# Two Silu quads per table switch, edge corrections on GpSimd, and the width-31 convolution begun one section earlier

**Profiler page.** The page is one execution under the profiler, slowest core; times in us unless marked ns, Lnnn a source line. Parts: engine busy times, 40 slices in busy tenths (PEclk is TensorE's granted clock), DMA queues, the critical chain, the costliest instruction groups (busy, mean ns, idle before and its releaser), DMA issues.

```text
span 2440.7 us, 37502 instructions; the slowest of 8 cores (2425.7 to 2440.7 us)
## 1 busy us (share of the span) xinstructions
PE 2007.1 (82%) x9386; PEld 805.4 (33%) x9560; DVE 1613.7 (66%) x2686; ACT 1604.8 (66%) x2265; POOL 402.3 (16%) x333
## 2 busy tenths in 40 slices
PE   2759879987789878789778988898779887888797
PEld 1315323432224422225333533344223342222333
DVE  1575877479754688644896488757877467854583
ACT  1555668577875789894445467756888578989351
POOL 0001430012200022200230033100321001110022
PEclk9769989999999989899998999999989999899899
DMA  7618997655475333556665542353322431111433
GB/s 187 161 43 187 211 207 169 168 126 131 102 141 186 101 107 97 112 135 186 162 148 154 177 138 88 98 176 107 95 65 93 149 128 61 53 42 62 146 122 112
DMA packets 107051, 313.22 MB, mean 128 GB/s; under 512 B 12320, under 2 KB 13344, under 8 KB 106272
## 3 DMA queue, kind: packets, MB, share of 16 engines
q1 hardware_dynamic: 95904, 261.54, 33.3%
q0 software_dynamic: 10944, 49.29, 14.8%
HBM read 318.64 MB, written 66.06 MB: 158 GB/s over the span
## 4 chain that ended last, share of the span: by engine, by line
PE 41%; DVE 19%; ACT 17%; issue 15%; DMA 6%; SPq 1%; DVEq 1%; ACTq 1%; POOL 0%; POOLq 0%
PE ps L819 8%; PE ps L806 7%; PE ps L677 4%; ACT e L937 4%; ACT L836 4%; PE ps L735 3%; DVE acc L1178 3%; PE ps L666 3%; ACT f L943 3%; ACT sp L952 3%; PE ps L787 3%; DVE G L1220 3%; DVE G L1223 3%; DVE V L1220 3%; DVE V L1223 2%
## 5 line engine op out<-in xcount | busy, mean ns | idle before, releaser
L806 PE MATMUL ps<-hT,W 128*128 128x512 bf16 x2739 | 670.2, 394 | 113.1 <-DVE G L1223 72.5
L806 PEld LDWEIGHTS ps<-hT,W 128*128 128x128 bf16 x2816 | 265.8, 100 | 483.1 <-issue 228.2
L952 ACT ACTIVATE sp<-e 128x1024 f16<-128x1024 bf16 (+2 forms) x320 | 297.3, 929 | 151.1 <-DVE e L1148 147.4
L598 POOL TENSOR_TENSOR actb<-sl,V 128x1024 bf16<-128x1024 f32 x88 | 210.3, 2390 | 1079.7 <-ACT sl L1050 1010.7
L1178 DVE SCALAR_TENSOR_TENSOR acc<-hc,pv,acc 128x512 f32<-128x512 f32 x480 | 382.5, 841 | 0.0
L819 PE MATMUL ps<-actb,W 128*128 128x512 bf16 x1357 | 344.1, 392 | 10.2 <-issue 4.8
L937 ACT ACTIVATE e<-ps 128x1024 bf16<-128x1024 f32 (+2 forms) x320 | 285.6, 892 | 73.9 <-PE ps L719 37.5
L943 ACT ACTIVATE f<-ps 128x1024 bf16<-128x1024 f32 (+2 forms) x320 | 286.2, 894 | 32.3 <-PE ps L735 31.7
L735 PE MATMUL ps<-sp,chs 128*128 128x512 f16 (+3 forms) x640 | 185.4, 374 | 125.5 <-ACT sp L952 124.6
L1148 DVE TENSOR_SCALAR e<-e 128x1024 bf16<-128x1024 bf16 (+2 forms) x320 | 135.0, 422 | 228.9 <-ACT e L937 228.2
L1155 DVE TENSOR_TENSOR f<-e,f 128x1024 bf16<-128x1024 bf16 (+2 forms) x320 | 200.3, 626 | 119.4 <-ACT f L943 117.7
(11 more groups left out here) (108 smaller groups left out, 1984.6 us busy)
## 6 DMA issues: line engine op xcount, KB each, us to landing
W<-wb SPq DMA_DIRECT2D x252, 512.0 KB, 3.7
W<-wb SPq DMA_DIRECT2D x112, 352.0 KB, 3.0
xr<-xs SPq DMA_DIRECT2D x96, 256.0 KB, 4.6
W<-w POOLq DMA_DIRECT2D x36, 512.0 KB, 12.9
xr<-x SPq DMA_DIRECT2D x72, 256.0 KB, 5.1
wb<-W SPq DMA_DIRECT2D x36, 512.0 KB, 10.7
wb<-w POOLq DMA_DIRECT2D x36, 512.0 KB, 7.6
xs<-X SPq DMA_DIRECT2D x32, 256.0 KB, 4.5
```

Of the source, the lines that this page charges most:

```text
L598: e.tensor_tensor(out=actb[:, 2 * qd:2 * qd + 2, :], in0=sl[:, :, :], in1=V2[qd % 2][:, :, :], op=ALU.mult).then_inc(sm["pr"], 1)
L806: ins = e.matmul(ps[:, b, :], lhsT=wt[:, 256 * kk + c:256 * kk + c + 128], rhs=hT2[:, kk, :], start=kk == 0, stop=kk == 7)
L952: e.activation(out=sp[g % 2][:, :, c0:512], in_=ee[g % 3][:, :, c0:512], func=AF.Ln, bias=1.0).then_inc(sm["ln"], 1)
```

**Timings so far.**

- median of 3 runs: 2441.94 us (2440.92 to 2472.34)
- profiled execution: time, span of its slowest core: 2442.2 us, 2440.7 us
- spans of the 8 cores: 2425.7 to 2440.7 us
- PE busy: 2007.1 us (82%)
- DVE busy: 1613.7 us (66%)
- ACT busy: 1604.8 us (66%)
- POOL busy: 402.3 us (16%)
- chain that ended last: PE 41%, DVE 19%, ACT 17%, issue 15%, DMA 6%

**Computes.**

```python
for l in range(2):                               # x: (8, 2048, 1024) float32
    h = rmsnorm(x, g_mix[l])
    a_val, a_gate, b_u, b_v, c_q, c_k, c_v = split(h @ w_in[l])
    y_a = silu(layernorm(causal_dwconv31(a_val * sigmoid(a_gate))))         # 256 channels
    y_b = gelu(b_u) * (W_s @ layernorm(gelu(b_v)) + b)                      # 256, chunks of 128
    y_c = stick_breaking_attention(c_q, c_k, c_v)                           # 8 heads of 64
    x = x + (concat(rms(y_a), rms(y_b), rms(y_c)) * g_out[l]) @ w_out[l]
    h = rmsnorm(x, g_ffn[l])
    gate, val = split(causal_dwconv3(h @ w_up[l]))                          # 2 x 2816 channels
    x = x + (silu(gate) * val) @ w_down[l]
return rmsnorm(x, g_final)
```

**Modification.**

- **Silu.** It runs in place on the gate buffers, two quads one after the other at every eighth "up" step; there are now four gate buffers and three value buffers (two of each and a separate Silu buffer before).
- **Width-3 corrections.** The third VectorE instruction of an "up" step is gone; GpSimd adds the corrections, one instruction for the gates and one for the values of a quad.
- **Width-31 convolution.** Taps 0 to 11 are placed in the section that produces their input. The rest follows in the window: up to 31 within its "up" steps for tiles with 48 or 64 slots, partly in the "dn" steps for the others. For tiles with 48 or 64 slots the chain behind the convolution begins in the "up" steps, and its Silu stands beside the last quad's. The first tile has 17 taps in its own section.
- **Two squares** of that chain (cs, cq) move from ScalarE to GpSimd.
- **Order of "dn" steps.** The first halves of output blocks 0 and 1 come before their second halves.
- **Setup.** The work on the mixing matrices and their bias comes after the first norm, in the first section.

```diff
+DN_ORDER = [(0, 0), (0, 1), (1, 0), (1, 1), (0, 2), (0, 3), (1, 2), (1, 3)] + [(m, p) for m in range(2, 8) for p in range(4)]
+DN_POS = {mp: n + 1 for n, mp in enumerate(DN_ORDER)}
...
+        if o is not None and a is not None:
+            for t in range(3):
+                add("cv", a, t)
+        if a is not None and o is None:
+            add("setup", 0)
+            for t in range(4):
+                add("cv", a, t)
...
+                if a is not None and m in (5, 6, 7):
+                    add("cv", a, m - 2)
...
+                if o is not None and 8 <= k < 14:
+                    add("cv", a, k - 2)
...
-        k_up = (11, 13, 22, 31)[a % 4] if a is not None else 0
         done_s = 0
-        done_k = 0
+        done_k = 12
+        early = a is not None and a % 4 >= 2
+        head = chain(a)[:6] if early else []
+        tail = chain(a)[6:] if early else chain(a) if a is not None else []
+        k_up = 31 if early else 12 + (5, 8)[a % 4] if a is not None else 0
         for u in range(44):
...
-            while a is not None and k_up * (u + 1) // 44 > done_k:
+            while a is not None and done_k < 31 and 12 + (k_up - 12) * (u + 1) // (37 if early else 44) > done_k:
                 add("cv", a, done_k)
                 done_k += 1
-            if u % 4 == 1 and u >= 5:
+            if early and u >= 37 and head:
+                add(*head.pop(0))
+            if u % 8 == 0 and u >= 8:
+                add("gc", i, u // 4 - 2)
+                add("gc", i, u // 4 - 1)
+            if u % 8 == 1 and u >= 9:
+                add("silu", i, u // 4 - 2)
                 add("silu", i, u // 4 - 1)
             if x is not None and 12 <= u < 44 and u % 4 == 3:
                 add("n1q", x, (u - 12) // 4)
...
-        tail = chain(a) if a is not None else []
-        at = 4 if k_up == 31 else 19
-        for q in range(32):
-            m, part = divmod(q, 4)
+        at = 2 if early else 14
+        for n, (m, part) in enumerate(DN_ORDER):
             add("dn", i, m, part)
-            if q == 1:
+            if n == 0:
+                add("gc", i, 10)
+            if n == 1:
                 add("silu", i, 10)
+                if early:
+                    add(*tail.pop(0))
             if part == 3:
...
+                slot_steps(a, ns + n - 28)
+            while a is not None and done_k < 31 and k_up + (31 - k_up) * (n + 1) // 13 > done_k:
                 add("cv", a, done_k)
                 done_k += 1
-            if tail and q >= at:
+            if tail and n >= at:
                 add(*tail.pop(0))
-            if q == 2 and i % 4 < 3:
...
-    k = 0
+    k = 17
     for n in range(18):
         slot_steps(0, n)
         if n < 16:
             add("sb", 0, n)
-            while k < 2 * (n + 1) and k < 31:
+            while k < 17 + n + 1 and k < 31:
                 add("cv", 0, k)
...
-    for k in range(2):
+    for k in range(4):
         G2.append(alloc("G2%d" % k, [128, 2, 512], F32))
+    for k in range(3):
         V2.append(alloc("V2%d" % k, [128, 2, 512], F32))
-    sl = alloc("sl", [128, 2, 512], F32)
     th = alloc("th", [128, 2, 512], F32, at=R)
...
+                elif k == "gc" and i % 4 > 0:
+                    qd = s[2]
+                    n3 = i - i // 4 - 1
+                    both = corr[:, 4 * qd:4 * qd + 4, :].rearrange("p (a b) t -> p b a t", b=2)
+                    e.wait_ge(sm["t2"], 44 * i + 4 * qd + 4)
+                    e.wait_ge(sm["co"], n3 + 1)
+                    e.wait_ge(sm["c2"], n3 + 1)
+                    e.tensor_tensor(out=G2[qd % 4][:, :, 0:2], in0=G2[qd % 4][:, :, 0:2], in1=both[:, 0],
+                                    op=ALU.add).then_inc(sm["gc"], 1)
+                    e.tensor_tensor(out=V2[qd % 3][:, :, 0:2], in0=V2[qd % 3][:, :, 0:2], in1=both[:, 1],
+                                    op=ALU.add).then_inc(sm["vc"], 1)
...
+                    e.wait_ge(sm["t2"], 44 * i + 4 * qd + 4)
+                    if i % 4 > 0:
+                        e.wait_ge(sm["vc"], 11 * (i - i // 4 - 1) + qd + 1)
                     if qd == 0:
                         e.wait_ge(sm["dn"], 32 * i)
-                    e.tensor_tensor(out=actb[:, 2 * qd:2 * qd + 2, :], in0=sl[:, :, :], in1=V2[qd % 2][:, :, :],
+                    e.tensor_tensor(out=actb[:, 2 * qd:2 * qd + 2, :], in0=G2[qd % 4][:, :, :], in1=V2[qd % 3][:, :, :],
                                     op=ALU.mult).then_inc(sm["pr"], 1)
+                elif k == "cs":
+                    e.wait_ge(sm["po"], 8 * i)
+                    for c in range(2):
+                        e.wait_ge(sm["cd"], 2 * i + c + 1)
+                        e.tensor_tensor(out=yT[:, c, :], in0=acc[:, c, :], in1=acc[:, c, :],
+                                        op=ALU.mult).then_inc(sm["cs"], 1)
+                elif k == "cq":
+                    e.wait_ge(sm["mv"], i + 1)
+                    for c in range(2):
+                        e.wait_ge(sm["si"], 2 * i + c + 1)
+                        e.tensor_tensor(out=yT[:, c, :], in0=acc[:, c, :], in1=acc[:, c, :],
+                                        op=ALU.mult).then_inc(sm["cq"], 1)
...
-            for l in range(L):
-                e.wait_ge(sm["wm"], l + 1)
-                for h in range(4):
-                    ins = e.matmul(ps[64 * (h % 2):64 * (h % 2) + 64, l, 128 * (h // 2):128 * (h // 2) + 128],
-                                   lhsT=on1, rhs=wsT[l][:, h, :], start=True, stop=True, skip_group_check=True)
-                ins.then_inc(sm["wr"], 1)
-            e.wait_ge(sm["bb"], 4)
 
             for s in STEPS:
                 k, i = s[0], s[1]
-                if k == "n1m":
+                if k == "setup":
+                    b = BANK["setup", 0]
+                    free(("setup", 0))
+                    for l in range(L):
+                        e.wait_ge(sm["wm"], l + 1)
+                        for h in range(4):
+                            c = 256 * l + 128 * (h // 2)
+                            ins = e.matmul(ps[64 * (h % 2):64 * (h % 2) + 64, b, c:c + 128], lhsT=on1,
...
-                        if m == 0:
+                        if m < 2:
...
+                        dst = G2[qd % 4][:, pr, :]
+                        e.wait_ge(sm["pr"], max(11 * i + max(qd - 3, 0), 0))
+                        if u == 0:
                             e.wait_ge(sm["gl"], 2 * min(i + 2, 8))
                         elif u == 4:
+                            e.wait_ge(sm["vn"], 4 * min(i + 2, 8))
+                        elif u == 8:
                             e.wait_ge(sm["yb"], 2 * min(i + 2, 8))
+                        elif u == 12:
+                            e.wait_ge(sm["ys"], 2 * min(i + 2, 8))
...
+                        dst = V2[qd % 3][:, pr, :]
+                        e.wait_ge(sm["pr"], max(11 * i + max(qd - 2, 0), 0))
+                        if u == 9:
+                            e.wait_ge(sm["mx"], 2 * min(i + 2, 8))
...
-                    e.wait_ge(sm[taps_done(i, 4 * qd + 2)[0]], taps_done(i, 4 * qd + 2)[1])
-                    e.wait_ge(sm["pr"], 11 * i + qd)
-                    if qd == 0:
-                        e.wait_ge(sm["mx"], 2 * min(i + 2, 8))
-                    e.activation(out=sl[:, :, :], in_=G2[qd % 2][:, :, :], func=AF.Silu).then_inc(sm["sl"], 1)
+                    e.wait_ge(sm["t2"], 44 * i + 4 * qd + 3)
+                    if i % 4 > 0:
+                        e.wait_ge(sm["gc"], 11 * (i - i // 4 - 1) + qd + 1)
+                    g2 = G2[qd % 4]
...
+                if k == "setup":
+                    e.wait_ge(sm["mk"], 80)
+                    for l in range(L):
+                        e.tensor_scalar_mul(out=pvt[l][:, PV_CW:PV_CW + 62], in0=pvt[l][:, PV_CW:PV_CW + 62],
+                                            scalar1=0.5).then_inc(sm["hw"], 1)
+                        for h in range(4):
+                            ins = e.tensor_tensor(out=wsT[l][:, h, :], in0=wtmp[:, l, h, :], in1=trm[:, :], op=ALU.mult)
+                        ins.then_inc(sm["wm"], 1)
+                    e.wait_ge(sm["wr"], 1)
+                    b = BANK["setup", 0]
+                    for l in range(L):
+                        for c in range(2):
+                            e.scalar_tensor_tensor(out=bsb[l][:, c, :], in0=ps[:, b, 256 * l + 128 * c:256 * l + 128 * c + 128],
+                                                   scalar=pvt[l][:, PV_SB + c:PV_SB + c + 1], in1=bsb[l][:, c, :],
+                                                   op0=ALU.mult, op1=ALU.add).then_inc(sm["bb"], 1)
+                    e.wait_ge(sm["hw"], 2)
+                    e.wait_ge(sm["bb"], 4)
+                elif k == "n1s":
...
-                    if i % 4 > 0:
-                        if u == 0:
-                            e.wait_ge(sm["co"], i - i // 4)
-                            e.wait_ge(sm["c2"], i - i // 4)
-                        e.wait_ge(sm["t2"], 44 * i + u + 1)
```

(67 more changed lines are left out.)

14 lines of the change are left out of this document (removed), and 2 rows, old and new, of the table SEMS.

**Outcome.** Faster: a run takes 2.2% less time than it did.

The changed kernel takes 2386.62 us (median, 2385.54 to 2390.68) where the kernel before takes 2442.51 us: ratio 0.9777, 95% interval 0.976 to 0.9794, a gain of 56 us (54.5 by the ratio). Forecast were 2350 us and a gain of 92 us.

What follows compares the result with a forecast made beforehand. No engine was taken to bound the whole kernel: TensorE bounds sections, while in most windows three engines wait in turn. Gains of 114 us, less 14 for sections and about 8 for squares and later Silus, gave 92: 2350 us, range 2305 to 2405.

Steps and rivals of the forecast that it cites:

- window of tile 3: Window at 1158 us, taken as bound by VectorE: gives back 17 us of the 33 us of VectorE removed.
- the discount: In the windows, the path gives back less than what is removed, as three engines are near balance; 17 of 33 at 1158 us.
- Silu pairs as a gain: In the windows, pairs and the chain's Silu beside the last quad drop about twelve table loads, 15 us of ScalarE.
- a queue on GpSimd: Other side: corrections queue behind 2.4 us products, hold every Silu pair; fuller VectorE queues stall sections; windows stay, about 2455 us.
- the convolution's taps: Twelve taps per tile, 24 instructions of 0.84 us, 20 us of VectorE, leave the windows for sections where TensorE hides them.
- windows of tiles 1, 2, 5 and 6, 15 each: Four windows with 20 or 36 slots among "up" steps: 15 us each of 33 VectorE and 15 ScalarE us, 60 together.
- windows of tiles 0 and 4, 7 each: Windows without corrections: each gains 7 us, 14 in the sum.
- last window: The last window gains 5 us.
- first tile's attention: First attention, 116 to 174 us, loses 17 tap pairs, 28 us of VectorE, but the slots' chain remains: gains 12 us.
- setup behind the first norm: At the start, the first norm's matmuls wait for the setup until 39.7 us, about 6 us too long: gains 6.
- seven sections, 2 each: Taps bring VectorE to 44 of 52 us in sections, costing perhaps 2 us in each of seven: 14 lost.
- slower squares on GpSimd, Silus that come later: Slower GpSimd squares in exposed chains and Silus that come later cost about 8 us.

**Why the prediction was right in direction and too high in size.**

**The main cause of the gain is that VectorE no longer adds the corrections.** The kernel before with this part alone took 2379.97 us against 2442.78 (ratio 0.9747, 0.9728 to 0.9766). The whole change took 2386.62 us (0.9777). The changed kernel with the corrections back on VectorE took about 2433 us (0.9926, 0.99 to 0.9952), and with single Silus, corrections and convolution all undone it took as long as the kernel before (1.0005).

**Why small additions cost that much.** The forecast counted 88 corrections in a tile, at the mean of their row, 0.3 us. There are 44 in a tile, 264 in all; its 13 us per window is still right, as it is a sixth of what the rows of both halves show together, 78.7 us. In the window of tile 3 it then took back 17 us for the 33 that leave (20 of taps, 13 of corrections). The row of the other half in the kernel before, and the instructions of two lines there (minimum, median and maximum in ns); line 1230 is the correction, line 1223 the tap before it:

```profile
L1230 DVE TENSOR_TENSOR G<-G,corr 128x2 f32<-128x2 f32 x132 | 39.0, 296 | 14.1 <-DVE G L1223 0.5
...
L1230 DVE TENSOR_TENSOR G<-G,corr x132: 160/161/1720, 500.8 to 2390.0; 128x2 f32<-128x2 f32 x132
L1230 DVE TENSOR_TENSOR V<-V,corr x132: 160/161/2260, 502.6 to 2391.8; 128x2 f32<-128x2 f32 x132
...
L1223 DVE SCALAR_TENSOR_TENSOR G<-ps,pv,G x176: 747/749/751, 231.7 to 2389.2; 128x510 f32<-128x510 f32 x176
```

The mean hides two populations: 230 corrections took 160 to 165 ns, and 34 took 417 to 2260 ns. The timeline of the kernel before shows what such a one waited for:

```profile
1190.22 2.36 POOL L598 TENSOR_TENSOR actb<-sl,V 128x1024 bf16<-128x1024 f32 x1 [7.24 <-ACT sl L1050]
1190.87 1.72 DVE L1230 TENSOR_TENSOR G<-G,corr 128x2 f32<-128x2 f32 x1
...
1192.51 0.74 DVE L1220 SCALAR_TENSOR_TENSOR V<-ps,pv,V 128x511 f32<-128x511 f32 x1
...
1194.25 5.51 PE L806 MATMUL ps<-hT,W 128*128 128x512 bf16 x23 [1.45 <-DVE V L1223]
```

GpSimd's product of the Silu and the values runs from 1190.22 to 1192.58. The correction of two columns starts inside it and ends at 1192.59, with it. The next tap starts late, and TensorE then sits idle for 1.45 us until a bank is free. All 34 long corrections ended within 0.03 us of the end of a GpSimd instruction, 27 of them with this product. The 264 corrections were busy for 78.7 us, of which 264 x 0.161 = 42.5 us is their own and 36 us such waiting; another 28.6 us was idle time just ahead of them. In the "up" steps of tile 3, 42 corrections took 19.6 us in the trace. These steps in the kernel before and with the corrections alone moved (slowest core; busy us of TensorE, its weight loads, VectorE, ScalarE and GpSimd, then clock and DMA):

```profile
1158.25:1263.00 104.75, 80.05 (x345) 31.60 (x351) 92.87 (x147) 45.33 (x56) 36.99 (x28) 1.00 0.61 152
...
1149.76:1232.20 82.44, 77.69 (x354) 33.68 (x352) 73.46 (x105) 44.42 (x55) 45.64 (x46) 1.00 0.81 190
```

VectorE lost 19.4 us and the stretch 22.3 us (22.6 in the median over the cores). So the discount was wrong for the corrections, whose time came back in full here; it was wrong the other way for the taps, as told below. The waiting did not pass to the instructions around them: with the corrections alone moved, the taps of the wide convolution took 813 ns in the mean (841 before). How much of the 62 us is the waiting for GpSimd, and how much the corrections' own time, was not taken apart: no run kept the corrections on VectorE and shortened GpSimd's products.

The Trainium skill, "SBUF — State Buffer", section "Who interferes with whom", says that a VectorE instruction with two SBUF inputs, or in a two-port mode, and a GpSimd instruction that reads SBUF exclude each other for the whole instruction, and that outside those modes VectorE with at most one SBUF input does not contend. The trace agrees on both sides: the correction has two SBUF inputs and waits to the product's end, and the tap of line 1223, with one input in PSUM, never left 747 to 751 ns in 176 instructions.

**The step that failed: Silu pairs as a gain.** The forecast counted 15 us less of ScalarE per window as part of 15 us of gain in each of four windows, and named a queue on GpSimd as the way in which this could fail, with the small corrections waiting behind the products. It gave no price to what the products of a pair do to VectorE. The changed kernel with one Silu per table switch was faster: ratio 0.9613 (0.9578 to 0.9649), 2358.29 us, though it had 137 table loads of 1.283 us and not 97. Against that kernel the pairs bought 4 us in the four stretches that hold those loads and cost 26 us in the "up" steps of tiles 0, 3, 4 and 7 and 8 us in the "dn" steps. This holds with the corrections off VectorE: with them back on it, pairs and the new place of the convolution together gained 8 to 19 us (ratio 0.9926 with both, 1.0005 with neither). What a pair does is seen in the changed kernel, tile 3:

```profile
1173.76 5.11 POOL L635 TENSOR_TENSOR actb<-G,V 128x1024 bf16<-128x1024 f32 x2 [2.34 <-ACT G L1091]
1174.17 5.24 DVE L1221 SCALAR_TENSOR_TENSOR acc<-hc,pv,acc 128x512 f32<-128x512 f32 x2
...
1179.33 0.74 DVE L1263 SCALAR_TENSOR_TENSOR G<-ps,pv,G 128x511 f32<-128x511 f32 x1
...
1181.07 1.44 PE L859 MATMUL ps<-hT,W 128*128 128x512 bf16 x3 [4.28 <-DVE G L1266]
```

Two products stand back to back, 5.11 us. Two taps that take 1.4 us by themselves take 5.24, and TensorE, which has three banks for the "up" steps, runs dry and idles for 4.28 us. The banks bridge one product of 2.4 us better than two: in the "up" steps of tile 4 TensorE's longest wait for VectorE was 4.8 us beside pairs and 1.7 us beside single Silus. With attention beside it attention's clamp (e<-e) is what is caught (changed kernel, tile 4):

```profile
1384.97 1.28 ACT L889 ACT_TABLE_LOAD   x1
...
1386.27 2.00 ACT L1091 ACTIVATE G<-G 128x1024 f32<-128x1024 f32 x2
1387.59 4.65 POOL L635 TENSOR_TENSOR actb<-G,V 128x1024 bf16<-128x1024 f32 x2 [75.24 <-ACT G L1091]
1388.29 1.28 ACT L889 ACT_TABLE_LOAD   x1
...
1390.07 2.25 DVE L1191 TENSOR_SCALAR e<-e 128x256 bf16<-128x256 bf16 x1 [3.41 <-ACT e L990]
...
1393.98 6.33 PE L859 MATMUL ps<-hT,W 128*128 128x512 bf16 x16 [4.77 <-DVE G L1266]
```

From 1384.97 to 1389.57 ScalarE evicts nothing: two loads and two Silus. Then a clamp of 128x256 takes 2.25 us, as it ends with the products at 1392.24, and TensorE has idled for 4.77 us. Its next 16 matmuls take 6.33 us, 396 ns each: after this idling the granted clock was 0.50, the lower of its two levels (1.2 GHz), from 1392.7 to 1399.5 us. The mean granted clock of this stretch of "up" steps was 0.95, and 1.00 in the kernel with single Silus. Of the 11.4 us by which the stretch is longer on the slowest core (100.45 against 89.07), TensorE idled for 5.9 (14.6 against 8.7) and worked for 5.4 (85.86 against 80.42), at the lower mean clock. The two sources of the pair's cost, ScalarE's 4.6 us and GpSimd's 4.7 us, were not taken apart. Cutting the products to 32 columns in the changed kernel brought tile 3's "up" steps from 92.0 to 83.1 us, all that single Silus bring (83.6), but tile 4's only from 100.4 to 94.6 us, where single Silus bring 89.3. So in tile 3 the products are enough to explain it; in tile 4, with table loads in the pair, a part remains that they do not explain.

**The step that failed beside it: the convolution's taps.** The forecast took 20 us of VectorE out of each window, by placing twelve of the 31 taps in the section ahead, and counted on part of it. With the taps, and the chain of norms behind them, put back where they were, the changed kernel took 2388.00 us (ratio 0.974, 0.9705 to 0.9776): no difference that can be told. Busy time leaving a window in which three engines take turns gave nothing by itself. Why the windows didn't use it was not settled: in tile 1 the "dn" steps got shorter (118.9 to 111.7 us) and the "up" steps longer by more (136.6 to 147.2 us). Six steps of the chain moved into these "up" steps; that they are the cause was not shown.

**The sum, term by term.** Differences in us between the kernel before and the changed kernel, medians over the cores; they add up to the measured 56 us only roughly:

| term of the forecast | forecast | measured |
|---|---|---|
| windows of tiles 1, 2, 5 and 6, 15 each | -60 | -40.3 (-0.6, -14.1, -8.8, -16.8) |
| window of tile 3 | -17 | -14.2 |
| windows of tiles 0 and 4, 7 each | -14 | +11.2 (+3.2, +8.0) |
| last window | -5 | -8.6 |
| first tile's attention | -12 | +0.5, with its section |
| setup behind the first norm | -6 | -6.5 |
| seven sections, 2 each | +14 | each within 1 |
| slower squares on GpSimd, Silus that come later | +8 | not told apart |

- Tiles 0 and 4 are the largest miss, 25 us. They have no corrections, so they got only what costs: with single Silus the same windows took 212.2 and 204.2 us, and not 218.5 and 215.9, and were 3 to 4 us shorter than in the kernel before (215.3 and 207.9).
- The four windows missed by 20 us, nearly all of it in tiles 1 and 5.
- The first tile missed by 12 us. Its attention, with the chain behind it, fell from 77.0 to 68.0 us, but its section rose from 46.6 to 54.8 us, as it took the setup and 17 tap pairs.
- Sections hide the taps. VectorE went from 23.6 to 34.4 us busy in a section of 52.2 us that stayed as long. The 14 us set against them were not needed, which offset part of the misses.
- The setup. The first norm starts 6.9 us sooner. By itself this gave nothing: with single Silus, corrections and convolution undone and the setup still behind the first norm, the first window began at 226.7 us, and at 227.1 in the kernel before.
- Tile 3's window came out near its forecast, but for another reason: the corrections alone gave 22.6 us in its "up" steps, and the pairs took back 8 to 10. The near hit of this term is luck.
- Squares. On GpSimd one takes 1.07 to 1.10 us, on ScalarE it took 0.62 us; the kernel that kept them on GpSimd and undid the three parts took as long as the kernel before.

**What stays open.** The changed kernel with single Silus took 2358.29 us (0.9613), the kernel before with the corrections alone moved 2379.97 us (0.9747). So 22 us (1.3% by the ratios) come from other parts once the pairs are gone. Of these, buffers, squares, order of the "dn" steps and setup gave nothing together without the corrections' move (1.0005), the buffers with the Silu in place nothing by themselves (1.0001), and the convolution's place nothing beside the pairs. Which of them gives it was not isolated.

**What to carry to other kernels.**

Read minimum, median and maximum of a cheap instruction before pricing it by its mean: here a mean of nearly twice the median was a wait for another engine. Do not discount all busy time alike: here the corrections' time came back in full in one stretch, and that of the taps not at all. A VectorE instruction with two SBUF inputs, however small, is badly placed in the stream that frees TensorE's banks while GpSimd has long instructions to run. Grouping work to save table loads makes bursts on every engine behind it; compare the burst with the slack (here three PSUM banks) and not only the sum of busy times.

**What the runs showed of the hardware.**

- A VectorE addition of 128x2 elements with both inputs in SBUF took 160 to 165 ns in 230 of 264 cases. The other 34 took up to 2260 ns and ended with a GpSimd instruction, 27 of them with its product of 128x1024 elements. The reverse shows as well: where the corrections alone were moved, GpSimd's correction of a quad's gates took 201 ns at least and 453 ns in the median, and the typical one ended 0.06 us behind the VectorE tap that was under way when it began.
- A table load took 1283 ns in all 145 cases of the kernel before. ScalarE's instruction ahead of it had ended at most 0.02 us earlier in every case after the first, and in 133 cases the next one began within 0.02 us of its end. The Trainium skill, "ScalarE: Activation LUTs", section "What ACT_TABLE_LOAD costs", adds about 1.4 us of draining to each switch; this trace does not agree: a load between instructions that were ready cost 1.3 us in all.
